# Forgetting attention of the samples: another order of copies, maximum, scores and weighing on three engines

## The edit

The arithmetic and all instructions stay the same, and so do the semaphore waits of each; only the order in which three engines issue them within a sample's round is another. `maximum(b - 1)` now comes in the round of `b`, behind the first copy of keys.

```diff
@@ TensorE
                 score(b, 0)
                 turn(b, 2)
                 score(b, 1)
-                if b:
-                    turn_probs(b - 1)
                 turn(b, 3)
                 score(b, 2)
                 if b:
-                    weigh(b - 1)
+                    turn_probs(b - 1)
                 score(b, 3)
                 if b:
+                    weigh(b - 1)
                     gather(b - 1)
@@ ScalarE
                 copy_keys(b, 0)
+                copy_keys(b, 1)
                 if b:
                     exponent(b - 1)
-                copy_keys(b, 1)
                 copy_keys(b, 2)
+                copy_keys(b, 3)
                 if b:
                     copy_probs(b - 1)
-                copy_keys(b, 3)
-                if b:
                     copy_out(b - 1)
@@ VectorE
                 copy_keys(b, 0)
+                if b:
+                    maximum(b - 1)
                 copy_keys(b, 1)
...
                 add(b, 0)
+                copy_keys(b, 2)
+                add(b, 1)
                 if b:
                     choose(b - 1)
-                copy_keys(b, 2)
-                add(b, 1)
                 copy_keys(b, 3)
                 add(b, 2)
                 add(b, 3)
-                maximum(b)
                 if b:
                     copy_out(b - 1)
+            maximum(NB - 1)
             choose(NB - 1)
             copy_out(NB - 1)
```

## What the kernel has to compute

```python
def _fox_sample(q, kv_new, logf_new, past_kv, past_logf):
    kv = jnp.concatenate([past_kv, kv_new], axis=1)
    c = jnp.cumsum(jnp.concatenate([past_logf, logf_new], axis=1), axis=1)
    s = einsum('bqhd,bshd->bhqs', q, k) * 64 ** -0.5 + cq - ck    # 4 heads of 64
    p = softmax over the keys up to the query's position
    return einsum('bhqs,bshd->bqhd', p, v)
```

## Baseline

| what | value |
|---|---|
| time, median of 3 runs | 4271.49 us (4271.3 to 4288.73) |
| profiled execution | 4277.97 us, span 4276.2 us |
| first turned keys copied to last output copy of the stage | 1710.8 to 1913.4 us of the span |
| share of TensorE's matmuls, whole span | 87% |
| mean granted TensorE clock, whole span | 0.908 |
| VectorE copy of keys (L3767), mean | 690 ns |
| ScalarE copy of keys (L3701), mean | 593 ns |
| VectorE add of the bias (L3774), mean | 692 ns |
| ScalarE copy of the output (L3715), mean | 384 ns |
| TensorE idle before scores, 1767 to 1895 us | 11.3 us in 5 waits, on L3767 |

### One profiled run, no edit

The page is one execution under the profiler, slowest core; times in us unless marked ns, Lnnn a source line. Parts: engine busy times, 40 slices in busy tenths (PEclk is TensorE's granted clock), DMA queues, the critical chain, the costliest instruction groups (busy, mean ns, idle before and its releaser), DMA issues. The chain is left out here.

```text
span 4276.2 us, 51827 instructions
## 1 busy us (share of the span) xinstructions
PE 3736.6 (87%) x19454; PEld 2804.1 (66%) x19454; DVE 2002.8 (47%) x3063; ACT 1547.6 (36%) x2582; POOL 600.3 (14%) x921
## 2 busy tenths in 40 slices
PE   7999976799999784778689967699999999999997
PEld 6777853555656662442478844487887888788775
DVE  4143325777865786322454254534443443443333
ACT  3243423354444444211243242323433432442232
POOL 2001000354556100213121000000000000000000
PEclk9999985899999787867699977899999999999998
DMA  4233221310110213626454114633332333332222
GB/s 149 85 108 123 88 81 34 92 48 22 39 42 21 79 41 130 226 94 185 118 142 131 37 68 167 205 99 103 119 123 94 128 123 96 106 120 88 73 85 72
DMA packets 266349, 425.86 MB, mean 100 GB/s; under 512 B 48755, under 2 KB 154594, under 8 KB 264642
## 3 DMA queue, kind: packets, MB, share of 16 engines
q1 hardware_dynamic: 221430, 297.26, 21.9%
q0 software_dynamic: 35424, 119.86, 9.3%
q10 hardware_dynamic: 9248, 5.46, 0.5%
HBM read 337.99 MB, written 86.60 MB: 99 GB/s over the span
## 5 line engine op out<-in xcount | busy, mean ns | idle before, releaser
L2900 DVE TENSOR_TENSOR ff_wl<-ff_w_raw,ff_w 128x2048 fp32r<-128x2048 f32 x128 | 293.4, 2292 | 309.5 <-ACT ff_w L2788 308.6
L2692 PE MATMUL ff_p<-ff_h,ff_wl 128*128 128x512 f32 x1024 | 402.6, 393 | 31.5 <-DVE ff_wl L2900 23.5
L2753 PE MATMUL ff_p<-ff_w,ff_yl 128*128 128x512 f32 x1024 | 404.4, 395 | 12.3 <-DVE ff_yl L2910 9.6
L2753 PE MATMUL ff_p<-ff_wl,ff_yh 128*128 128x512 f32 x1024 | 401.4, 392 | 0.0
L2753 PE MATMUL ff_p<-ff_w,ff_yh 128*128 128x512 f32 x1024 | 401.3, 392 | 0.0
L2692 PE MATMUL ff_p<-ff_h,ff_w 128*128 128x512 f32 x1024 | 400.4, 391 | 0.0
L2692 PE MATMUL ff_p<-ff_hl,ff_w 128*128 128x512 f32 x1024 | 400.4, 391 | 0.0
L1617 ACT ACTIVATE att_e<-att_p 128x512 f32<-128x512 f32 (+3 forms) x432 | 205.1, 509 | 308.8 <-PE att_p L1505 305.7
L2788 ACT ACTIVATE ff_w<-ff_w_raw 128x2048 fp32r<-128x2048 f32 x128 | 244.6, 1911 | 150.2 <-PE ff_p L2753 113.0
L1669 DVE TENSOR_REDUCE att_mx<-att_p 128x1 f32<-128x512 f32 (+3 forms) x432 | 230.2, 573 | 84.6 <-PE att_p L1536 59.9
L2910 DVE TENSOR_TENSOR ff_yl<-ff_y,ff_yh 128x512 fp32r<-128x512 f32 x256 | 171.5, 689 | 202.3 <-ACT ff_yh L2802 202.3
(11 more groups left out here) (742 smaller groups left out, 7616.3 us busy)
## 6 DMA issues: line engine op xcount, KB each, us to landing
ff_w_raw<-in_w_ff SPq DMA_DIRECT2D x128, 1024.0 KB, 5.3
att_raw<-scratch_feat SPq DMA_DIRECT2D x72, 256.0 KB, 4.2
scratch_feat<-proj_f SPq DMA_DIRECT2D x68, 256.0 KB, 2.0
smp_fox_kv<-in_cache_fox_kv SPq DMA_DIRECT2D x64, 256.0 KB, 5.4
smp_fox_kv<-in_cache_fox_kv POOLq DMA_DIRECT2D x64, 256.0 KB, 6.0
proj_w_raw<-in_w_in POOLq DMA_DIRECT2D x24, 512.0 KB, 4.3
proj_w_raw<-in_w_in POOLq DMA_DIRECT2D x40, 256.0 KB, 4.0
proj_x<-in_x_prompt POOLq DMA_DIRECT2D x16, 512.0 KB, 4.4
```

Source lines behind the costliest of these rows:

```text
L2692: last = mm(p[:, bank, :], lhs(a, c), b[:, c, :], start=(c == 0 and a is wl), stop=(c == KC - 1 and a is w and b is h))
L2753: last = mm(bank, a[:, v % NY, cols], b[:, U % 2, o:o + 512], start=(q == 0 and s == 0 and a is yl), stop=(q == UB - 1 and s == 3 and a is ...
L2900: v_.tensor_tensor(wl[:, U % 2, :], w_raw[:, U % 2, :], w[:, U % 2, :].bitcast(F32), ALU.subtract).then_inc(w_lo, 1)
```

## A guess before measuring

TensorE's order of work was taken as the bound. Waits giving 2 us in seven rounds, about 1 us lost in the last, and about 1 us a round from the clock made 5 to 7 us: 4265 us, range 4238 to 4283.

## Timing with the edit

The kernel now needs 0.57% less time.

The kernel after the change takes 4255.52 us (median of 6 runs, 4248.35 to 4260.77), the kernel before beside it 4275.61 us (6 runs, 4271.3 to 4288.73). The ratio is 0.9943, with a 95% interval of 0.9928 to 0.9958. The two medians alone are 20 us apart, which is 0.47%; the ratio says 0.57%, about 24 us. So the gain is clear, and it lies so near to 0.5% that the runs do not say on which side. The execution after that was profiled took 4260.28 us, with a span of 4258.6 us against 4276.2 before.

What follows compares the result with a forecast made beforehand.

Steps and rivals of the forecast that it cites:

- The waits: TensorE's idle times in a round: 2.26 us removed, 1.3, 0.1 and 0.6 us added, so 0.3 us a round gained.
- 2.26 us would go before the first score: TensorE's one long idle time a round goes, since the first score then needs only one copy of keys.
- 1.3 come back before the second: TensorE idles about 1.3 us before the second score at full clock, none at half; the second copy follows the maximum.
- 0.6 come into the open before the folding: Folding directly follows weighing and waits for the 0.81 us output copy, before hidden under the last score: about 0.6 us exposed.
- terms for the second copy: VectorE starts its first copy at 1.0 us, copies 0.69, takes the maximum with small parts 2.8, copies 0.69: 5.3.
- The 0.1 us for the exponent ahead of the third copy: On ScalarE the exponent (2.03 us) stands before the third copy of keys, costing about 0.1 us more a round.
- 0.3 us a round: Net gain from the rearranged waits, 2.26 - 1.3 - 0.1 - 0.6, giving 2 us in seven rounds.
- one more microsecond in the last round: In the last round the maximum waits for weighing and folding: about 1 us lost.
- The term of the clock: Third turn and a score leave the half-clock stretch behind the turned probabilities: about 1 us a round likely gained.
- the slow stretch behind the turned probabilities: Part of a round where the granted clock is 0.50 and a turn of 1.0 us takes 1.97.
- The feared other side: Clock stays at half into the next round's turns and scores: 4 us a round, kernel at 4295 us.

## Looking back

### Why the prediction had the side and the waits right and the size too small

The forecast was 4265 us, 6.5 us less than before, with a chance of 0.71 for a change within 0.5% and of 0.19 for a gain over 0.5%. The kernel got faster by 20 us by the medians (0.47%) and by 0.57% by the ratio of the runs, three to four times the forecast, and at the border between those two chances. The measured 4255.52 us lies in the range of 4238 to 4283 us, but so did the time before, so that this alone says little for the reasoning.

**The main cause of the gain is TensorE's granted clock.** From 1784 to 1868 us it was 0.72 on average before and 1.00 after. The same work of a round takes 17.15 us instead of 24. The clock no longer falls once TensorE's waits in a round are two short ones of 1.7 us together instead of one of 2.26 us. What shows that the waits set the clock, and the clock the gain: the old order in all engines, with only the 2.26 us wait filled by 16 useless turns, gained as much as the change within the noise (ratio 0.9945, against 0.9943); and the new order, with 2.32 us of VectorE work added ahead of the second copy of keys, lost 47 us, of which the added work itself explains about 19.

**The waits were right.** The prediction said that 2.26 us would go before the first score, 1.3 come back before the second because the maximum now stands ahead of the second copy, and 0.6 come into the open before the folding. Measured were 1.20 to 1.25 and 0.49 us. (Its own terms for the second copy, 1.0, 0.69, 2.8 and 0.69, add up to 5.2 us and not to the 5.3 that it wrote, which gives 1.2 us of idle time, as measured.) The 0.1 us for the exponent ahead of the third copy did not show: no wait stands before the third score. It allowed 0.3 us a round; rounds at full clock shrank from 17.57 to 17.15 us, 0.42 us. Seven rounds of it are 3 us, about a ninth of what the stage gained.

**Of the one more microsecond in the last round 0.46 us came.** The prediction had the last maximum wait for weighing and folding. From the start of the folding of the last but one sample to the last turned probabilities it took 6.19 us before and 6.65 after. To the last output copy it took 21.9 and 22.0 us, since the clock rose a little before the end only after the change.

**The term of the clock was mis-sized.** The prediction kept the slow stretch behind the turned probabilities as a given and only moved a turn and a score out of it, for about 1 us a round. In fact neither fall in the round stayed. Of the 26.6 us of the stage about 24 are the clock's, 3.4 us a round on average over seven rounds, and 6.4 in those that had taken 23.9, instead of 1. Its sum was loose too: 2 us from the waits, less 1, plus 1 in each of seven rounds are 8 us and not 5 to 7. The trace of before held a hint: its two rounds from 1742 to 1777 us ran at 1.00 throughout and took 17.6 us, with the same order and the same waits of 2.2 us. A round of 24 us was therefore not a property of the work, and what keeping the clock up could be worth was to be read as 24 less 17.6, over 6 us a round, rather than as one turn and one score. That the change would in fact keep it up, neither that trace nor the prediction gave a reason for.

**The feared other side did not come.** It was that the clock stays low into the next round's turns and scores. In the traced execution the clock is 1.00 in each window from 1764 to 1868 us. Its dip lies earlier, at 0.76 and 0.81 from 1756 to 1764 us, in the first round, and is over before the next round's turns.

**Neither part of the change keeps the clock up alone.** With TensorE's new order alone the ratio was 0.9991, and with the new order of VectorE and ScalarE alone 1.0008. The first leaves a 1.28 us wait behind the turned probabilities, since the last keys are copied late; the second a 1.14 us wait ahead of them, since TensorE asks for them early, beside one of 1.19 us. In both the clock averaged 0.83 to 0.85. In the traced executions the stage was 8.8 and 2.3 us shorter than before, against 26.6 with both parts. With 12 useless turns in the one wait beside the probabilities they came to 0.9948 and 0.9963. A gain can thus belong to a combination and be hardly there in each half.

The Trainium skill, "TensorE: Matmul & The Clock Gate", section "What's actually happening", says that the throttled state is the default and that activity releases it, with half and full clock as the only two states. The traces agree: 0.50 and 1.00 are the levels, and the means between them belong to windows in which it changed. Its section "A second HAM failure mode: psum-queue depth-cycling" tells of another kernel in which TensorE's short idle stretches between groups of matmuls came often enough to make the clock swing. The traces agree so far: with waits of only 1.19 and 1.14 us in a round it swung too.

**What stays open.** Kernels whose waits in a round were 2.26 us, 1.19 and 1.14, or 0.32, 1.28 and 0.49 lost the clock again and again, and so did the one with 3.60 and 0.49; those with 1.7 us or less together mostly held it. Only these kernels were measured, and what it is in the waits that counts is not shown. Their nearness to the turned probabilities is not needed: before, no wait lay next to them, and the clock still fell inside them in each of the last five rounds. Nor is a wait the last thing before each fall. In every kernel here some falls begin inside the turned probabilities or right behind them, whose 3.76 us are made of matmuls of only 32 columns; with TensorE's new order alone three of seven did, with VectorE's and ScalarE's alone all seven, and after the change the one in the first round. So these matmuls probably have a share in it, but no run changed them, and none filled a wait with narrow ones. Nor is it settled why the first two rounds of before held the clock with waits of 2.2 us.

### What to carry to other kernels

Where the granted clock swings within a loop, a wait of TensorE can cost all that a round takes longer at the lower clock, and not its own length alone: here about 0.5 us less waiting went with almost 7 us less a round. Expect much or next to nothing: each half of the change alone had a ratio within 0.1% of 1. Read the slow rounds of a stage against its fastest round; if the instructions and waits are the same, and the granted clock differs, the difference is the clock's. To learn whether it is the clock before rearranging anything, fill the wait with useless matmuls into a bank that is overwritten anyway.

### What the runs showed of the hardware that was not expected

More work on TensorE made the kernel faster: 16 turns of the identity matrix a round, 1.91 us of work, took 17 us off the 4279 us. And the clock fell while TensorE was at work: with its new order alone, it fell in three of seven rounds inside the 32 matmuls of 32 columns, which then took 4.22 to 4.39 us instead of 3.76. In the 17 us before, TensorE had waited only 0.49 and 0.32 us.
